# Order of value product, transposition, copy and exponentials in two attentions of a transformer trunk

## The diff under test

In every step of both attentions TensorE now does the value product of head n-2 ahead of the transposition of head n-1. ScalarE now does the copy of the turned probabilities of head n-1 ahead of the exponentials of head n. No instruction, wait, buffer or shape is different; only the places in the two lists are.

```diff
@@ ScalarE, attention(k), for n in range(STEPS) @@
+                    m = n - TURN_LAG
+                    if 0 <= m < HEADS:
+                        g = k * HEADS + m
+                        act.wait_ge(probs_turned, g + 1)
+                        if m >= 2:
+                            act.wait_ge(pv_done, g - 1)
+                        nc.scalar.activation(probT[:, m % 2, :], ps[:, 4 + m % 2, 0:LOG], ACT.Copy).then_inc(probT_made, 1)
                     if n < HEADS:
                         g = k * HEADS + n
                         act.wait_ge(masked, g + 1)
...
-                    m = n - TURN_LAG
-                    if 0 <= m < HEADS:
-                        g = k * HEADS + m
-                        act.wait_ge(probs_turned, g + 1)
-                        if m >= 2:
-                            act.wait_ge(pv_done, g - 1)
-                        nc.scalar.activation(probT[:, m % 2, :], ps[:, 4 + m % 2, 0:LOG], ACT.Copy).then_inc(probT_made, 1)
@@ TensorE, attention(k), for n in range(STEPS), behind the logits of head n @@
-                    m = n - TURN_LAG
-                    if 0 <= m < HEADS:
-                        g = k * HEADS + m
-                        pe.wait_ge(exp_done, 2 * (g + 1))
-                        if m >= 2:
-                            pe.wait_ge(probT_made, g - 1)
-                        for i in range(3):
-                            mm = pe.transpose(ps[:, 4 + m % 2, i * P:(i + 1) * P], prob[:, m % 2, i * P:(i + 1) * P], ident)
-                        mm.then_inc(probs_turned, 1)
                     m = n - PV_LAG
                     if 0 <= m < HEADS:
...
+                    m = n - TURN_LAG
+                    if 0 <= m < HEADS:
+                        g = k * HEADS + m
+                        pe.wait_ge(exp_done, 2 * (g + 1))
+                        if m >= 2:
+                            pe.wait_ge(probT_made, g - 1)
+                        for i in range(3):
+                            mm = pe.transpose(ps[:, 4 + m % 2, i * P:(i + 1) * P], prob[:, m % 2, i * P:(i + 1) * P], ident)
+                        mm.then_inc(probs_turned, 1)
```

## The computation

```python
# layer 0: keys that were not chosen are masked
logits = einsum('bqhd,bqkhd->bqhk', qb, kg) * scale
probs = softmax(where(valid, logits, -inf))
o = einsum('bqhk,bqkhd->bqhd', probs, vg)
# layer 1: causal, with a decay bias
logits = einsum('bqhd,bshd->bhqs', qb, k) * scale + fq[..., None] - f_keys[:, :, None, :]
probs = softmax(where(causal, logits, -inf))
o = einsum('bhqs,bshd->bqhd', probs, v)
```

## The kernel as it stood

| what | value |
| --- | --- |
| measured time, median of 3 (lowest to highest) | 1280.67 us (1279.21 to 1281.22) |
| profiled execution: its time, its span | 1280.06 us, 1278.3 us |
| TensorE matmul busy | 1231.1 us (96%) |
| VectorE busy | 952.4 us (75%) |
| ScalarE busy | 843.7 us (66%) |
| granted TensorE clock, mean of the core | 0.992 |
| TensorE on the chain that ended last | 90% of the span |

### One profiled run, no edit

One profiled execution on the slowest core, in us unless ns is written; L12 is line 12 of the kernel. 1 busy time (PEld: TensorE's weight loads), 2 busy tenths in 40 slices (PEclk: granted clock), 3 DMA queues, 4 the chain that ended last, 5 costly groups with the idle time before them and its releaser, 6 DMA issues.

```text
span 1278.3 us, 16296 instructions
## 1 busy us (share of the span) xinstructions
PE 1231.1 (96%) x5838; PEld 1017.6 (80%) x5838; DVE 952.4 (75%) x1092; ACT 843.7 (66%) x913; POOL 234.8 (18%) x117
## 2 busy tenths in 40 slices
PE   6999999999999988999999999999999999999996
PEld 6787788888887776888888888888888888888885
DVE  5696644333453474998989889889889889889896
ACT  6436654443466573777777777777777777777775
POOL 5562236555433300020000000000000000000110
PEclk9999999999999999999999999999999999999999
DMA  7443369655433307899999999999999999999991
GB/s 266 161 162 118 111 232 337 225 176 187 165 134 137 129 1 290 289 406 421 398 411 354 390 387 363 393 406 348 406 381 352 410 390 356 397 375 359 408 368 36
DMA packets 55246, 371.81 MB, mean 291 GB/s; under 512 B 6512, under 2 KB 6784, under 8 KB 12800
## 3 DMA queue, kind: packets, MB, share of 16 engines
q1 hardware_dynamic: 51968, 359.21, 73.7%
q0 software_dynamic: 3168, 11.54, 2.2%
q10 hardware_dynamic: 32, 0.02, 0.0%
HBM read 355.52 MB, written 15.20 MB: 290 GB/s over the span
## 4 chain that ended last, share of the span: by engine, by line
PE 90%; DVE 4%; ACT 3%; issue 2%; DMA 1%; SPq 0%; DVEq 0%; ACTq 0%
PE ps L1436 28%; PE ps L1438 28%; PE ps L1437 28%; PE ps L1725 2%; DVE scratch L1034 1%; ACT scratch L674 1%; DVE x_lo L890 1%; PE ps L1555 1%; DVE w_lo L863 1%; PE ps L1518 1%; PE ps L1699 0%; PE ps L1565 0%; PE ps L1463 0%; DMA bf_rows<-b_f 0%; ACT w_hi L532 0%
## 5 line engine op out<-in xcount | busy, mean ns | idle before, releaser
L1152 DVE TENSOR_TENSOR w_lo<-raw,w_hi 128x2048 fp32r<-128x2048 f32 x261 | 594.9, 2290 | 69.4 <-ACT w_hi L748 69.0
L748 ACT ACTIVATE w_hi<-raw 128x2048 fp32r<-128x2048 f32 x261 | 498.8, 1919 | 74.2 <-PE ps L1438 73.9
L1436 PE MATMUL ps<-w_hi,x_hi 128*128 128x512 f32 x1152 | 456.9, 397 | 1.7 <-DVE x_lo L890 1.1
L1438 PE MATMUL ps<-w_hi,x_lo 128*128 128x512 f32 x1152 | 450.3, 391 | 0.0
L1437 PE MATMUL ps<-w_lo,x_hi 128*128 128x512 f32 x1152 | 449.3, 390 | 0.0
L1438 PEld LDWEIGHTS ps<-w_hi,x_lo 128*128 128x128 f32 x1152 | 216.6, 188 | 46.3
L1436 PEld LDWEIGHTS ps<-w_hi,x_hi 128*128 128x128 f32 x1152 | 216.8, 188 | 45.2 <-issue 1.9
L1437 PEld LDWEIGHTS ps<-w_lo,x_hi 128*128 128x128 f32 x1152 | 216.9, 188 | 43.1
L1334 POOL TENSOR_TENSOR w_lo<-raw,w_hi 128x640 fp32r<-128x640 f32 (+2 forms) x70 | 173.4, 2479 | 262.6 <-ACT w_hi L532 262.5
L863 DVE TENSOR_TENSOR w_lo<-raw,w_hi 128x1408 fp32r<-128x1408 f32 (+3 forms) x73 | 136.8, 1883 | 113.7 <-ACT w_hi L532 113.7
L532 ACT ACTIVATE w_hi<-raw 128x2048 fp32r<-128x2048 f32 (+2 forms) x73 | 133.7, 1851 | 60.5 <-PE ps L1438 33.0
(11 more groups left out here) (202 smaller groups left out, 772.7 us busy)
## 6 DMA issues: line engine op xcount, KB each, us to landing
raw<-moe_stream SPq DMA_DIRECT2D x264, 1024.0 KB, 7.5
raw<-pre_stream SPq DMA_DIRECT2D x67, 1024.0 KB, 4.9
xs<-y_sb SPq DMA_DIRECT2D x16, 512.0 KB, 9.0
xhat<-xs POOLq DMA_DIRECT2D x7, 512.0 KB, 11.5
ys<-y_sb POOLq DMA_DIRECT2D x7, 512.0 KB, 9.0
h<-x SPq DMA_DIRECT2D x1, 1024.0 KB, 5.0
out<-xhat SPq DMA_DIRECT2D x4, 256.0 KB, 3.3
cst<-consts SPq DMA_DIRECT2D x1, 600.0 KB, 9.2
```

Of the source, the lines that this page charges most:

```text
L748: nc.scalar.activation(w_hi[:, (PRE + m) % SPLIT, :], raw_at(s, UNIT), ACT.Copy).then_inc(hi_made, 1)
L1152: nc.vector.tensor_tensor(w_lo[:, i, :], raw_at(s, UNIT), w_hi[:, i, :].bitcast(F32), ALU.subtract).then_inc(lo_made_dve, 1)
L1436: pe.matmul(dst, xh, wh, start=first, stop=False)
L1438: return pe.matmul(dst, xl, wh, start=False, stop=last)
```

## Measured

New time over old: 1.006, so slower.

The kernel takes 1287.82 us after the change (median of 4, 1285.32 to 1289.72) against 1280.41 us before (1279.21 to 1281.22): slower, ratio 1.006, 95% interval 1.0047 to 1.0073. That is 7.4 us, where 4.0 us were forecast, over the 1280.67 us of the first three executions.

What follows compares the result with a forecast made beforehand. No engine full; a one-head chain of exponentials, transposition and copy was to replace a two-head chain as the attentions' bound. Starts 2 x 1.0, plain pairs 3 x 0.20, spread pairs 2 x 5 x 0.16: 4.2 us; 1284.7 us, range 1281.2 to 1288.0.

Steps and rivals of the forecast that it cites:

- The chain through ScalarE: In the attentions: a copy waits for its head's transposition, that for its exponentials, and the next exponentials for the copy; 2.06 us a head.
- A turn: One pass of the one-head chain: 0.99 us exponentials and row sum, 0.05, 0.55 transposition, about 0.10, 0.37 copy; 2.06 us.
- the hand-over from transposition to copy: Within each head's turn, the time from the transposition's end to ScalarE's copy, estimated at about 0.10 us.
- The late start: At each attention's start head 1 can't run ahead of head 0's copy: 1.07 us later, summed as 2 x 1.0 us.
- Plain pairs of heads: Two heads without a spread round go from 3.92 to 4.12 us; about 3 x 0.20 us in the first attention.
- Pairs with a spread round: Two heads with a spread round, both attentions: 4.75 us against 4.59 us, summed as 2 x 5 x 0.16 us.
- The value product out of the old chain: The change takes the value product, about 0.65 us of TensorE, out of the two-head chain that sets 1.96 us a head.
- The rival: Quicker hand-over, near 1.85 us a head, saves some 0.12 us for each of 32 heads: about 1277 us; chance of faster 0.08.
- 4.2 us, all on the path: Both attentions' summed loss delays the kernel in full: the output projection waits for the last head, experts keep TensorE full behind.

## Afterwards

### Why the prediction had the direction right and the size too small

The kernel became 7.4 us slower (1280.41 to 1287.82 us, ratio 1.006); the prediction was 1284.7 us, 4.0 us over the 1280.67 us that the first three executions before the change had given, with a range to 1288.0 us. It counted one cost where there are two.

**The chain through ScalarE was right.** The prediction said that with the copy of a head's turned probabilities ahead of the next exponentials, exponentials, transposition and copy close a chain of one head. The trace shows it: in plain steps ScalarE idles 0.64 us ahead of each copy until the transposition of that head is done. With ScalarE's order changed alone the kernel took 1287.74 us, as with the full change, and its attentions grew by 2.30 and 1.35 us. The prediction also said that all of this is on the path, and it is: the time between the attentions did not shrink (297.90 us before, 297.86 after).

**The terms of the sum were near, in part because errors cancel.** A turn was priced at 2.06 us and measured 2.00: the hand-over from transposition to copy, estimated at 0.10 us, is 0.04 us (116.48 + 0.55 to 117.07). The late start was priced at 1.07 us; the second head's exponentials began 2.01 us after the first's (111.46 and 109.45 us) in place of 0.89 us (110.27 and 109.38), so 1.12 us, and 1.07 us in the second attention. Plain pairs of heads were to lose 0.20 us in the first attention; they lost 0.08 us there, and in the second, where the old order took 4.11 us for such a pair, they gained 0.11 us, which the prediction had left out. Pairs with a spread round (the rounds that turn finished columns for the projection) were priced at 0.16 us more in both attentions, from rows of the second. There it was 0.10 us (4.69 against 4.59). In the first it is 0.21 us on average: the new order takes 4.50 us for every such pair, the old one 4.20 and 4.42 us in turn. Sum forecast 4.2 us, measured 2.30 + 1.30 = 3.6 us.

**The value product out of the old chain gained nothing, as forecast.** The rival, that the time would fall to about 1277 us, would have needed a turn near 1.85 us. The attentions are as long with both halves of the change (34.50 and 35.43 us) as with ScalarE's half alone (34.50 and 35.48). With TensorE's order changed alone the kernel took 1290.87 us: the value product waits 0.97 us for a copy that comes behind the exponentials, and the transposition waits behind it.

**The step that failed is "4.2 us, all on the path", taken as the whole cost.** It assumed that TensorE's speed stays what it was, and so had no term for the clock. The chain accounts for 3.6 of the 7.4 us, and 3.8 us are left. The new order ends each attention with TensorE idler (4.5 to 4.7 of the last 6 us busy, 5.2 to 5.4 before), and behind that the clock can fall from 2.4 to 1.2 GHz: in the profiled execution from about 477.9 to 481.5 us, where matmuls of 512 columns start 0.43 us apart in place of 0.23, and the work behind the second attention took 1.5 us longer. With the new order in the first attention only, the stretch lay behind the first and cost 2.7 us. The trial by experiment: with twelve surplus transpositions at the end of each attention and nothing else, the full change took 1284.30 us and not 1287.82. With surplus work in the other waits of the attentions too it took 1284.88 us. So filling the idle time of TensorE gives back 2.9 to 3.5 of the 3.8 us.

**What stays open.** That these 2.9 to 3.5 us are all lost by half clock behind the attentions is argued and not shown: no profiled execution of the full change has both stretches, and the one there is was the quickest of four. What stays with the surplus work, 4.3 and 4.9 us over 1279.99 us, is the chain's 3.6 us and about 1 us that no run here assigns. The clock of the routing stage can be part of this: that stage took 13.53 us in the profiled execution before the change, 15.06 us with the full change, 16.04 us with surplus work in all waits and 13.36 us with surplus work at the ends alone. Whether the change makes it slow more often, one profiled execution of each kernel can't tell. The mean clock doesn't separate the two places either. Its median over the nine executions of the full change and of ScalarE's order alone is 0.989, over those before 0.992 and over the twelve with surplus work 0.991; but the profiled execution with surplus work in all waits had 0.989 too, with the clock full behind both attentions.

The Trainium skill bears on this. TensorE: Matmul & The Clock Gate, Part 1, names an idle state at 1.2 GHz and a busy state at 2.4 GHz and says that activity is what lifts the clock; the matmuls at 0.43 and 0.23 us agree. The same page of the Trainium skill, under "A second HAM failure mode", describes a kernel in which frequent short idle times between groups of matmuls make the clock swing; the trace agrees, with idle times of only 0.36 to 0.68 us ahead of the fall.

**Main cause of the measured loss:** the copy ahead of the exponentials makes one serial chain of each head on ScalarE (2.00 us a head, 0.64 us of it ScalarE waiting), 3.6 us. The idle time that it leaves on TensorE at the ends of the attentions costs about as much again, 3.5 us, which twelve idle-filling transpositions for each attention take away; half-clock stretches of 1.5 and 2.7 us behind the attentions were seen in the traces.

### What to carry to other kernels

In a software pipeline over several engines, an engine should do the work of a new item ahead of work that waits for the engine it has just fed; the other way round two stages become one chain, here exponentials, transposition and copy. When an order change lengthens such a stage, price it at the length of the new chain, and then look at how busy TensorE is at the end of it: here some 0.6 us less busy time in the last 6 us was followed, in some executions, by a loss of 1.5 to 2.7 us in clock. A profiled execution can be one in which the clock held, so the mean clocks of all executions should be read beside the one trace. The mean alone doesn't say where the clock was lost: compare the same stages of both traces, lined up by the same instruction and not by the same time.

### What the runs showed of the hardware

Idle times as short as 0.4 to 0.7 us, none of them long, were followed by half-clock stretches of some 3.5 to 7 us (477.9 to 481.5, and 144.7 to 151.4 us in the kernel with the new order in the first attention only). Such idle times don't always bring one: with ScalarE's order changed alone the profiled execution had none at either attention, and the kernel before the change has idle times of 0.80 us in its second attention and kept its clock there. How much clock an execution gets varies: the kernel with ScalarE's order changed alone took 1283.95 us at a mean clock of 0.992 and 1290.05 us at 0.985. And transpositions whose result nobody reads, placed in waits at the ends of the attentions, made the kernel 3.5 us faster.
